# Weight blocks stored by the host in slot order, one transfer each, and a different start of the first sequence

**Profile.** The page is one execution under the profiler, slowest core; times in us unless marked ns, Lnnn a source line. Parts: engine busy times, 40 slices in busy tenths (PEclk is TensorE's granted clock), DMA queues, the critical chain, the costliest instruction groups (busy, mean ns, idle before and its releaser), DMA issues.

```text
span 3091.1 us, 58539 instructions; the slowest of 8 cores (3075.8 to 3091.1 us)
## 1 busy us (share of the span) xinstructions
PE 2864.7 (93%) x20944; PEld 1595.8 (52%) x20944; DVE 1326.0 (43%) x2381; ACT 1286.5 (42%) x1753; POOL 574.6 (19%) x946
## 2 busy tenths in 40 slices
PE   5899989889998999999968999898899989999998
PEld 3345445555444448448443554455544444584583
DVE  4755335544335221222766553455543362212237
ACT  4255567885223110221452555688842131102124
POOL 4600011221101110111356000112211021001113
PEclk9999999999999999999989999999999999999999
DMA  7332320121434775665464223212014357745732
GB/s 176 76 88 57 61 34 22 29 41 13 37 40 130 94 101 66 78 83 79 134 149 105 69 47 61 41 29 41 16 13 42 54 127 93 103 61 76 95 56 109
DMA packets 262457, 218.25 MB, mean 71 GB/s; under 512 B 65570, under 2 KB 235554, under 8 KB 262180
## 3 DMA queue, kind: packets, MB, share of 16 engines
q0 software_dynamic: 230240, 113.00, 30.3%
q1 hardware_dynamic: 31940, 101.52, 10.4%
HBM read 290.77 MB, written 33.55 MB: 105 GB/s over the span
## 4 chain that ended last, share of the span: by engine, by line
PE 79%; DVE 8%; ACT 4%; issue 4%; DMA 3%; POOL 1%; DVEq 0%; SPq 0%; ACTq 0%; POOLq 0%
PE ps L470 58%; PE ps L712 7%; PE ps L687 4%; PE ps L637 3%; ACT pt L953 2%; PE ps L659 2%; PE ps L592 1%; PE ps L535 1%; PE ps L458 1%; DMA wslot<-w_ukv_v 1%; ACT pt L951 1%; PE ps L514 1%; DVE odf L1239 1%; DMA xsD<-x 1%; DVE onm L1225 1%
## 5 line engine op out<-in xcount | busy, mean ns | idle before, releaser
L470 PE MATMUL ps<-h2T,wslot 128*128 128x512 bf16 x2816 | 612.7, 379 | 0.0
L953 ACT ACTIVATE pt<-ps 128x1024 bf16<-128x1024 f32 (+1 forms) x576 | 528.3, 980 | 117.1 <-PE ps L687 116.1
L470 PEld LDWEIGHTS ps<-h2T,wslot 128*128 128x128 bf16 x2816 | 274.3, 98 | 325.2
L470 PE MATMUL ps<-hT,wslot 128*128 128x512 bf16 x1792 | 412.9, 379 | 4.3 <-DVE QT L1151 3.6
L951 ACT ACTIVATE pt<-ps 128x1024 bf16<-128x1024 f32 (+1 forms) x320 | 275.9, 894 | 226.0 <-PE ps L637 177.3
L995 ACT ACTIVATE sg<-ps 128x512 f32<-128x512 f32 x176 | 105.1, 597 | 634.8 <-PE ps L470 634.7
L712 PE MATMUL ps<-V,pt 128*128 128x129 bf16 x4352 | 332.6, 224 | 6.0 <-POOL pt L1544 4.9
L470 PE MATMUL ps<-wslot,hid 128*128 128x256 bf16 x2816 | 309.7, 273 | 0.0
L712 PEld LDWEIGHTS ps<-V,pt 128*128 128x128 bf16 x4352 | 254.9, 99 | 102.5 <-issue 96.0
L1307 DVE TENSOR_TENSOR hid<-ps,sg 128x512 bf16<-128x512 f32 x176 | 121.6, 691 | 419.3 <-PE ps L470 419.3
L470 PEld LDWEIGHTS ps<-wslot,hid 128*128 128x128 bf16 x2816 | 275.1, 98 | 32.5
(11 more groups left out here) (155 smaller groups left out, 3359.0 us busy)
## 6 DMA issues: line engine op xcount, KB each, us to landing
wslot<-w_ffn_gate POOLq DMA_DIRECT2D x44, 512.0 KB, 7.8
wslot<-w_ffn_up POOLq DMA_DIRECT2D x44, 512.0 KB, 9.7
wslot<-w_ffn_down POOLq DMA_DIRECT2D x16, 1408.0 KB, 13.2
xsA<-x SPq DMA_DIRECT2D x32, 512.0 KB, 10.0
xsD<-x SPq DMA_DIRECT2D x32, 512.0 KB, 3.3
y<-ys SPq DMA_DIRECT2D x32, 512.0 KB, 2.6
scr<-stg SPq DMA_DIRECT2D x24, 512.0 KB, 2.8
rtab<-rope_tabs SPq DMA_DIRECT2D x32, 256.0 KB, 4.1
```

The costliest lines, as they stand in the source:

```text
L470: ins = e.matmul(out, lhsT=lh, rhs=rh, start=i == 0, stop=i == n - 1)
L953: e.activation(out=p[:].rearrange("p (m q) -> p m q", m=2)[:, :, 0:w], in_=pair(r).rearrange("p (m q) -> p m q", m=2)[:, :, 0:w], func=AF.Exp,
```

**Timings so far.**

| What | Before |
|---|---|
| time (two runs) | 3093.77 and 3465.31 us |
| time of the profiled execution | 3092.66 us |
| its span, slowest core (all cores) | 3091.1 us (3075.8 to 3091.1) |
| granted TensorE clock, mean | 0.983 |
| PE busy | 2864.7 us, 93% of the span |
| DVE, ACT, POOL busy | 43%, 42%, 19% |
| software queue q0 (GpSimd's) | 230240 packets, 113.00 MB, 30.3% of 16 engines |
| queue q1 (SyncE's) | 31940 packets, 101.52 MB, 10.4% |
| 0 to 40 us: PE busy, DMA | 9.86 us, 175 GB/s |
| 40 to 60 us: PE busy, DMA | 16.10 us, 253 GB/s |
| 80 to 100 us: PE busy, matmuls | 17.35 us, 145 |

**Reference program.**

```python
h = rmsnorm(x, attn_norm)
dq, dk, dv, cq, ckv, kr, ga, gb = split(h @ w_in)   # cq 384, ckv 256, kr 32 columns: the "latents"
od = diff_attention(rope(dq), rope(dk), dv, lam)    # chunk-causal, 8 heads
q  = rmsnorm(cq, q_norm) @ w_uq                     # branch B, 8 heads of 64 + 32 (rotary)
kv = rmsnorm(ckv, kv_norm) @ w_ukv
om = mla_attention(q, kv, rope(kr))
x  = x + (sigmoid(ga + b0) * (od_normed @ w_o_diff) + sigmoid(gb + b1) * (om @ w_o_mla)) @ w_out
h  = rmsnorm(x, ffn_norm)
x  = x + (silu(h @ w_ffn_gate) * (h @ w_ffn_up)) @ w_ffn_down
x  = x + (p @ w_ple) * sigmoid(rmsnorm(x, ple_norm) @ w_ple_gate + b)
return rmsnorm(x, final_norm)
```

**Patch.**

- The host stores each block of weights as its slot holds it: 128 rows, and in a row all that a partition of the slot gets, contiguous. Every block is one transfer.
- In the first sequence the products with the latents' weights lag the transposes of x by three tiles in place of one, on all engines; what follows them moves along, so that the loop has 22 rounds and not 20. The second sequence keeps its offsets.
- SyncE issues three tiles of x, then waits until the latents' weights are there, then issues the latents' gains and the rotary table, then x from tile 3 on. The small constants follow tile 9.
- In the first sequence GpSimd issues the blocks "mla" and "r0" inside the loop, at rounds 2 and 8, and not ahead of it.

```diff
-    w_in_d = din("w_in", [D, IN_COLS])
...
+    wb = {name: din("wb_" + name, [n, 128, w]) for name, n, w in (
+        ("lat", 1, 8 * 672), ("mla", 1, 7 * 512), ("r0", 1, 19 * 256), ("n", 3, 8 * 512), ("vd", 2, 8 * 512),
+        ("c", 8, 28 * 128), ("wo", 2, 8 * 512), ("gu", 11, 16 * 256), ("dn", 4, NF * 256), ("pg", 2, 10 * 512))}
...
+        LAG = (3,) + (1,) * (nseq - 1)
...
             def pe_al(s):
...
-                for i in range(NT + 4):
+                lag = LAG[s]
+                for i in range(NT + lag + 3):
...
-                    if 3 <= i < NT + 3:
-                        t = i - 3
+                    if 0 <= i - lag - 2 < NT:
+                        t = i - lag - 2
                         use(("lt", s, t), 4)
...
-                    if 4 <= i:
-                        t = i - 4
+                    if lag + 3 <= i:
+                        t = i - lag - 3
                         if t == 0:
                             wait_w(("mla", s))
...
-                    if 1 <= i < NT + 1:
-                        t = i - 1
+                    if lag <= i < NT + lag:
+                        t = i - lag
                         if t == 0:
                             wait_w(("lat", s))
...
+            def load(key):
+                slot, _, before = loads[key]
+                if before is not None:
+                    b, n = w_last[before]
+                    e.wait_ge(full[b], n)
+                src = wb[key[0]][key[-1] if len(key) > 2 else 0]
+                e.dma_start(out=wslot[slot][:, 0:src.shape[1]], in_=src).then_inc(wfull[slot], 16)
+
             def pool_al(s):
...
+                for i in range(NT + lag + 1):
+                    if s == 0 and i == 2:
+                        load(("mla", s))
+                    if s == 0 and i == 8:
+                        load(("r0", s))
...
-                    load(("lat", s), (parts(("lat", s), (8, 672))[0], wview(w_lat_d)))
-                if s == 0:
+                    load(("lat", s))
                     of_x(s, 0)
                     of_x(s, 1)
-                load(("mla", s), (wqn, wview(w_uqn_d)), (wkn, wview(w_kn_d)), (wv, wview(w_v_d)))
...
-                    for t in range(1, 6):
-                        load_x(s, t)
+                    load_x(s, 1)
+                    load_x(s, 2)
+                    e.wait_ge(wfull[loads[("lat", s)][0]], loads[("lat", s)][1])
                 e.dma_start(out=lgb[:, 0:384], in_=qn_d.partition_broadcast(128)).then_inc(d_lgb, 16)
                 e.dma_start(out=lgb[:, 384:640], in_=kvn_d.partition_broadcast(128)).then_inc(d_lgb, 16)
                 e.dma_start(out=tkr[:], in_=tabt_d).then_inc(d_lgb, 16)
                 if s == 0:
-                    load_consts()
+                    for t in range(3, 6):
+                        load_x(s, t)
                 for t in range(6, NT):
                     load_x(s, t)
+                    if s == 0 and t == 9:
+                        load_consts()
...
+    def blk(*mats):
+        return np.concatenate([m.reshape(m.shape[0] // 128, 128, m.shape[1]).transpose(1, 0, 2).reshape(128, -1)
+                               for m in mats], axis=1)
```

More of the change, by code:

```diff
@@ L101, in build_program @@
     scr_d = nc.dram_tensor("scr", [nseq, 2, 8, 16, 8, SQ], BF16, kind="Internal").ap()
-    def wview(wt):
-        return wt.rearrange("(c p) n -> p c n", p=128)
-    w_in_v = wview(w_in_d)
     G = ExitStack()
@@ L290, in build_program, with plan_load @@
         in_slot = {}
-        def plan_load(key, ndma, slot):
-            w_count[slot] += 16 * ndma
+        def plan_load(key, slot):
+            w_count[slot] += 16
             loads[key] = (slot, w_count[slot], in_slot.get(slot))
@@ L298, in build_program @@
         for s in range(nseq):
[L299 to L306, removed]
+            plan_load(("lat", s), 0)
+            plan_load(("mla", s), 1)
+            plan_load(("r0", s), 2)
+            plan_load(("n", s, 0), 0)
+            plan_load(("n", s, 1), 2)
+            plan_load(("n", s, 2), 0)
+            plan_load(("vd", s, 1), 2)
+            plan_load(("vd", s, 0), 1)
             for j in range(8):
-                plan_load(("c", s, j), 4, j % 3)
+                plan_load(("c", s, j), j % 3)
             rest = [("wo", s, nh) for nh in range(2)]
@@ L313, in build_program @@
             for i, key in enumerate(rest):
-                plan_load(key, {"wo": 1, "gu": 2, "dn": 1, "pg": 2}[key[0]], (2, 0, 1)[i % 3])
+                plan_load(key, (2, 0, 1)[i % 3])
         def parts(key, *dims):
@@ L898, in act_al @@
                     square_a(s, 1)
-                for i in range(NT + 4):
-                    if 2 <= i < NT + 2:
-                        t = i - 2
+                lag = LAG[s]
+                for i in range(NT + lag + 3):
+                    if 0 <= i - lag - 1 < NT:
+                        t = i - lag - 1
                         n = s * NT + t
@@ L919, in act_al @@
                         square_a(s, i + 2)
-                    if i >= 4:
-                        t = i - 4
+                    if i >= lag + 3:
+                        t = i - lag - 3
                         b = filled(("vm", s, t))
@@ L1089, in dve_al @@
                 e.memset(Vm[:, :, :, 64:65], 1.0).then_inc(v_one, 1)
-                for i in range(NT + 3):
-                    t = i - 2
+                lag = LAG[s]
+                for i in range(NT + lag + 2):
+                    t = i - lag - 1
                     n = s * NT + t
@@ L1108, in dve_al @@
                                       in_=bk(b).bitcast(BF16).rearrange("p (c t) -> p c t", c=8)).then_inc(back[b], 1)
-                    if 0 <= i - 3 < NT:
-                        u = slice((i - 3) * 128, (i - 2) * 128)
-                        b = filled(("lt", s, i - 3))
+                    if 0 <= t - 1 < NT:
+                        u = slice((t - 1) * 128, t * 128)
+                        b = filled(("lt", s, t - 1))
                         src = bk(b).bitcast(BF16).rearrange("p (c t) -> p c t", c=8)
@@ L1441, in of_x @@
                 rstd_of(nstat, 4 * (T % 16), n_sq, T + 1, n_rstd)
+            def load(key):
[5 more added lines that the diff above has]
+                e.dma_start(out=wslot[slot][:, 0:src.shape[1]], in_=src).then_inc(wfull[slot], 16)
             def pool_al(s):
                 nonlocal own
-                for i in range(NT + 2):
-                    if i >= 2:
-                        t = i - 2
+                lag = LAG[s]
+                for i in range(NT + lag + 1):
[3 more added lines that the diff above has]
+                        load(("r0", s))
+                    if i >= lag + 1:
+                        t = i - lag - 1
                         n = s * NT + t
@@ L1479, in pool_r @@
                     e.memset(QT[i][0:32, :], 0.0).then_inc(z_kq, 1)
[L1481 to L1490, removed]
             e.wait_ge(c_dve, 2)
             for s in range(nseq):
-                wqn, wkn, wv = w_mla(s)
                 if s == 0:
-                    load(("lat", s), (parts(("lat", s), (8, 672))[0], wview(w_lat_d)))
-                if s == 0:
+                    load(("lat", s))
                     of_x(s, 0)
                     of_x(s, 1)
-                load(("mla", s), (wqn, wview(w_uqn_d)), (wkn, wview(w_kn_d)), (wv, wview(w_v_d)))
-                wr, wrq, wrk = parts(("r0", s), (3, 256), (8, 256), (8, 256))
-                load(("r0", s), (wr, wview(w_uqr_d)), (wrq, wview(w_qc_d)[:, :, 0:256]), (wrk, wview(w_kc_d)[:, :, 0:256]))
+                else:
+                    load(("mla", s))
+                    load(("r0", s))
                 pool_al(s)
@@ L1507, in pool_prog @@
                     e.memset(KT[i][0:32, :], 0.0).then_inc(z_kq, 1)
[L1509 to L1519, removed]
-                pool_r(s)
[L1521 to L1534, removed]
+                load(("n", s, 0))
+                pool_r(s)
+                load(("n", s, 1))
+                load(("n", s, 2))
+                load(("vd", s, 1))
+                load(("vd", s, 0))
                 for j in range(2):
@@ L1537, in pool_prog @@
                     e.wait_ge(full[b], n)
-                    load_c(j)
+                    load(("c", s, j))
                 for _, _, _, _, mask, rst in ORDD:
@@ L1549, in pool_prog @@
                         if (h, qt) == (4, 2):
-                            load_c(2)
+                            load(("c", s, 2))
                 for j in range(3, 8):
-                    load_c(j)
+                    load(("c", s, j))
                 for nh in range(2):
[L1554 to L1561, removed]
+                    load(("wo", s, nh))
+                load(("gu", s, 0, 0))
                 pool_norm(s, "E")
-                wdv = w_d_d.rearrange("(f p) n -> p f n", p=128)
                 def load_p(g):
@@ L1577, in pool_prog @@
                         if (half, fb) != (0, 0):
-                            load_gu(half, fb)
```

(52 more changed lines are left out.)

**Forecast.** TensorE, busy for 93% of the span, was taken to bound the kernel, with only the first sequence's start changing, by 4 to 6 us. From 3093.8 us it took off 6 for 3088 us, range 3070 to 3103 us.

**After the run.** The kernel now needs 0.6% more time.

| | Before | After |
|---|---|---|
| time | 3090.64 to 3094.93 us | 3106.62 to 3122.82 us |
| ratio, 95% interval | | 1.006, 1.0042 to 1.0078 |
| time of the profiled execution | 3092.66 us | 3107.08 us |
| its span, slowest core (all cores) | 3091.1 us (3075.8 to 3091.1) | 3105.5 us (3091.2 to 3105.5) |
| granted TensorE clock, median of each die | 0.984, 0.983 | 0.981, 0.982 |

The account below looks back on a forecast made before the run.

Parts of the forecast that it names:

- Larger packets lie off the path and are worth about nothing: Weight loading on GpSimd's queue after the first 46 us: weights arrive in time, so larger packets and fewer issues gain about nothing.
- The second sequence keeps its order, so nothing changes there: Second sequence: its order stays as before, so no gain or loss was counted there.
- Weights, gains and three tiles of x land at 14 to 20 us: First sequence's start: 1.5 MB of x, 0.5 MB of gains and 1.4 MB of weights land at 14 to 20 us.
- The first product starts at about 30 us, and the first start saves 4 to 6 us: First sequence's al stage: first latent product behind tile 3's transposes, at about 30 us; latents end at 98 to 100, not 104.
- The time for the rounds themselves: First sequence's al stage after the first product: thirteen rounds of 4.4 us to 87, three of about 3.5 us to 98.
- The strongest way to a slower end: First sequence's al stage: tile 3 arrives 10 us later than estimated, stage ends at 109 us, kernel takes about 3099 us.

**Why the prediction was wrong.**

It forecast 3088 us, 6 faster, within 3070 to 3103. The change measured 3106.6 to 3122.8 us, ratio 1.006 (1.0042 to 1.0078): slower, and not faster.

**The cause.** Long packets of GpSimd's weight queue slow down SyncE's small but urgent transfers on the same 16 DMA engines. In one stretch of 4 us at the start of the second sequence the engines took 273 packets of each queue before (the weights' of 0.7 KB), and 76 of GpSimd's (of 8.6 KB) and 78 of SyncE's after. SyncE's share of the bytes fell from 0.53 of 0.71 MB to 0.30 of 0.95. With the order and the number of transfers of the change kept, but all weights except the latents' laid out so that their packets are 256 to 1024 bytes again, the kernel measures 1.0012 of before (1.0001 to 1.0023); the mean end of the eight cores in the profiled execution goes back by 10.7 of 14.5 us. That the cause is the packets' length is shown by this; how the engines choose between the queues is read from the counts alone, which are equal in some stretches of 4 us and not in others (477 and 247 in one). The Trainium skill, "DMA: Bandwidth & Descriptors", section "Queues, rings and completion order", states that each DMA engine goes round the queues with work and switches at packet boundaries; the equal counts fit this.

The 3.8 us that short packets don't give back stay open. The new start of the first sequence is the nearest suspect: put alone on the kernel before, it measured 3095.6 us or more, ratio 1.0033 (1.0009 to 1.0058).

**Where it was lost.** In three places TensorE waits longer, through VectorE, for a transfer of SyncE while weights load. At the start of the second sequence the rotary table takes 20.05 us instead of 14.39 and VectorE idles for it 16.66 us instead of 10.45 (core 1); TensorE's wait for normalized x grows from 21.2 to 27.3 us (mean of eight cores). Ahead of the FFN, where the awaited tile of x takes 11.22 us instead of 8.39 on one core, 12.6 us become 16.3. In the rotary products, for whose tables VectorE waits 13.8 us instead of 7.7 on core 1 in the second sequence, TensorE's wait grows from nothing to 2.9 us. Added up that is 12.7 us of the 14.5. TensorE's clock adds to it: from 1570 to 1580 us on core 1 the granted clock was 0.50 (its lower level, 1.2 GHz) after 10 us with 0.90 us of work. Before, it had fallen too, to 0.66 on average from 1560 to 1570 us, but was back at 1.00 in the next 10 us. How much of the rest is the clock wasn't separated. With one 1.2 MB block of weights moved away from the table, and nothing else, the first of these waits falls to 20.5 us and the ratio from 1.006 to 1.0031 (1.0017 to 1.0046), while the two others stay.

**Larger packets lie off the path and are worth about nothing.** This is the step that failed. It put at nothing a term that cost 10.7 of the 14.5 us. It looked at who waits for weights (nobody after 46 us), and not at who shares the engines with them. The rows to ask were those of SyncE's transfers: the rotary table (14.39 us) ahead of the second sequence's start and the tile of x (8.39 us) ahead of the FFN were already the longest pieces of the chain there.

**The second sequence keeps its order, so nothing changes there.** Wrong for the same reason. Its order is the same; its bytes compete otherwise. With the new layout and the old start of the first sequence the kernel took 3107.4 us or more, ratio 1.0085 (1.0047 to 1.0123), so the layout alone brings the loss.

**Weights, gains and three tiles of x land at 14 to 20 us.** About right for the latents' weights: issued at 1.97 us, they took 15.5 to 18.4 us on the eight cores (26.9 to 29.7 before), so that they were there at 17.5 to 20.4. Either half of the change does this without the other: strided weights with x held back took 17.7 to 20.4 us, and long packets with the old start 15.2 to 18.6 us.

**The first product starts at about 30 us, and the first start saves 4 to 6 us.** The mechanism was right (the product stands behind tile 3, tile 3 behind the weights), and two terms were mis-sized: 5 us were put down for the transfer of tile 3, and it took 6.8 to 11.0 us, behind 0.8 MB of gains and tables on its own queue; 4 us were put down for issuing, and tile 3 was issued 1.4 us after the weights had landed. The sum also took the upper end, 6 us, of its own 4 to 6. The product started at 33.6 us on average, the rotary products at 110.7 us against 111.0: a gain of 0.3 us. On cores 0 to 3 they start at 110.3 us; with tiles 3 to 5 issued ahead of those tables at 106.6, and with tiles 1 to 5 issued at once at 104.8, where the ratio to before is 1.003 (1.0016 to 1.0044). The time for the rounds themselves was right: from the first product at 36.5 us to the last transposed latents at 104.6 on the slowest core, 68 us, where the prediction counted 68 to 70.

**The strongest way to a slower end** was taken to be tile 3 arriving late, at 3099 us. It did take longer, but cost only the expected gain (the latents ended at 104.6 us on the slowest core, with 104.1 before); the loss came from stages that the prediction had ruled out.

**What to carry to other kernels.**

Before making a bulk stream's packets longer, list the transfers of the other queues that run at the same time and that an engine waits for: here they lost what the bulk stream gained. A bulk stream with slack did better here with short packets (ratio 1.0012 and not 1.006), or with one block issued after the urgent transfer (1.0031); long ones belong where the block itself is awaited, as the latents' weights, which took 15.2 to 18.6 us in the old start with long packets and 26.9 to 29.7 without. And when the consumers are made to lag, issue first what the first consumer now stands behind.

**What was not expected of the hardware.**

- In some stretches of 4 us the two queues get almost the same number of packets: 273 and 273, 235 and 232, 76 and 78, 53 and 52, with packets of 0.5 to 0.7 KB on the weights' side as with those of 7 to 10 KB. In others they don't: 477 of GpSimd's and 247 of SyncE's.
- The engines' time for the weights fell by a third (30.3% to 19.9% of the span) with packets of 6 KB on average instead of 0.5 KB, and the kernel still became slower, by 0.6%.
- In the first microseconds the attention gains (512 KB, SyncE) landed after 6.9 us on one core and 17.2 us on another of the same execution, with the latents' long packets beside them; the first transpose then came at 11.2 or at about 21 us.
